# Memory tokens loaded in the Z stage, own-row groups three units apart, and value projections cut in two halves, in an eight-core fp32 decoder step

## The chip, the cores and the metric

The kernel runs on all 8 cores of one Trainium2 chip; the cores do not talk to each other. The metric is the device time of the slowest core in microseconds. Each core owns 64 of the 512 prompt rows plus one sample row.

## The reference, cut to what matters

```
u = rmsnorm(h); [z | xBC | dt | pool_in | gate_ssd | gate_pool] = u @ w_in
SSD branch: conv(4) and SiLU on xBC -> x, B, C; dt = softplus(dt + bias)
  S_t = exp(dt_t A) S_(t-1) + dt_t x_t B_t^T ;  y_t = S_t C_t + D x_t
  y = grouped_rmsnorm(y * silu(z)) @ w_ssd_proj
pool branch: windowed means minus the token, a linear map per group
merged = sigmoid(gate_ssd) * ssd + sigmoid(gate_pool) * pool;  x += merged @ w_o
K, V = mem @ w_xk, mem @ w_xv   (256 memory tokens, 4 heads of 256)
x += softmax(q K^T) V @ w_xo ;  x += relu(x @ w_up)^2 @ w_down
```

## The kernel before, in words

All weights are cut into 93 units of 1 MB, numbered u = 0 to 92. SyncE loads them in order into a ring of five slots (nine from unit 61 on): the load of unit u waits until the unit that had its slot has been used. ScalarE copies each unit to a rounded part `w_hi` (`split_hi`, L388, a ring of three), VectorE computes the rest `w_lo` (`split_lo`, L399), both two units ahead of TensorE, which multiplies high by high, high by low and low by high. So every unit passes DMA, ScalarE, VectorE, TensorE, and each engine's program is one fixed list in which these splits stand between all other work. An engine that waits in its list holds back every split behind it.

The units, as this text calls them: B, C and x (0 to 11, with the convolution), z0 to z7 (12 to 19), pu0 to pu3 (20 to 23), ga0 to ga3 (24 to 27), gb0 to gb3 (28 to 31), pw (32), then keys K0, K1, K2, the eight units of `w_ssd_proj` (SSD), K3, four of `w_o` (O), values V0 and V1, four of `w_xq` (Q), V2, V3, four of `w_xo`, 16 up, 16 down. A stream unit (`stream`, L754) is 24 matmuls with 512 columns; a key unit (`keys`, L877) or value unit (`values`, L892) is 48 with 256 columns, about twice as long. Keys and values need the memory tokens, loaded as `mem_raw` by GpSimd's queue and split into `mem_hi` (ScalarE, L1153) and `mem_lo` (GpSimd, L556).

Between the stream units from z5 on stand the core's own rows, in four groups of heads. For each group: TensorE forms decay sums (`own_weights`, L783), ScalarE takes their exponential, VectorE multiplies dt into x (L1432) and the mask into the exponential (L1434, `mw`), TensorE multiplies one unit later (`own_outputs`, L793, L795, L799), and VectorE finishes y and the state (`own_finish`, L1442 to L1451). `OWN_W` says after which units the sums stand. The sample row's state goes in four steps (`STATE_AT`): ScalarE scales (L1120), VectorE updates and reads (L1459, L1465). `xs_own` holds the own rows of x, copied from PSUM by ScalarE (L1051).

After O, VectorE adds the result to the residual (`residual`, L1562), TensorE transposes the rows (`turn_rows`, L917), and VectorE and ScalarE make the operand of Q from them. The merge before O goes the same way (`ga`, L1545 and L1548). `keep_warm` (L911) is a matmul without a use. The sample's cached keys and values (`ks_t`, `vs_tok`, 1 MB each) come through GpSimd's queue.

## Time and profile before

| | |
|---|---|
| three runs | 534.42 us median, 533.43 to 535.54 |
| the profiled execution | 535.33 us, span of its slowest core 533.4 us |
| spans of the eight cores | 524.5 to 533.4 us |
| TensorE matmuls busy | 487.3 us, 91% of the span |
| VectorE busy | 385.0 us, 72% |
| ScalarE busy | 278.9 us, 52% |
| GpSimd busy | 33.9 us, 6% |
| HBM read | 105.39 MB |

The trace is that of the slowest core. Busy times overlap between engines; what counts is where TensorE stands idle or at half clock. In the rows below, L numbers are lines of the kernel before.

### The profile page before, as it was taken

How to read it: one execution, taken by the hardware profiler on the slowest of the kernel's cores; microseconds unless marked ns; L12 is line 12 of the kernel's file. 1: busy time of each engine (PE TensorE's matmuls, PEld its weight loads, DVE VectorE, ACT ScalarE, POOL GpSimd, SP SyncE). 2: the span in 40 equal slices, each digit the busy share in tenths (PEclk: the TensorE clock that was granted, in tenths of full speed). 3: DMA queues.
4: the chain of work that ended last, by engine and by line, in shares of the span. 5: the costliest groups of instructions: out<-in, count | busy, mean ns of one | idle time of the engine just before them, and what ended most of it. 6: DMA issues, size and time to landing. Idle time of an engine off the chain costs nothing.

```text
span 533.4 us, 6906 instructions; the slowest of 8 cores (524.5 to 533.4 us)
## 1 busy us (share of the span) xinstructions
PE 487.3 (91%) x2856; PEld 361.9 (68%) x2856; DVE 385.0 (72%) x421; ACT 278.9 (52%) x321; POOL 33.9 (6%) x52
## 2 busy tenths in 40 slices
PE   6889799799999999879984899899799999999994
PEld 6889699798989765434553885659477555555552
DVE  0989728978585895987983767767551479999883
ACT  2945625534242575604574645565552468777661
POOL 0010000000000305220003000010000000000000
PEclk9789969999999999959998799999999999999998
DMA  7940602222222378767999249979967899999920
GB/s 196 326 163 10 228 0 83 81 80 80 79 80 80 113 245 252 236 158 203 235 307 319 92 181 301 342 255 312 352 217 229 273 333 340 351 346 345 347 116 20
DMA packets 17097, 110.78 MB, mean 208 GB/s; under 512 B 2050, under 2 KB 2322, under 8 KB 4650
## 3 DMA queue, kind: packets, MB, share of 16 engines
q1 hardware_dynamic: 14189, 99.91, 57.0%
q0 software_dynamic: 1792, 8.46, 4.8%
q10 hardware_dynamic: 1085, 1.97, 1.6%
q8 instruction: 22, 0.36, 0.3%
q14 instruction: 9, 0.07, 0.0%
HBM read 105.39 MB, written 4.95 MB: 207 GB/s over the span
## 4 chain that ended last, share of the span: by engine, by line
PE 68%; DVE 13%; DMA 9%; ACT 5%; issue 3%; POOL 0%; ACTq 0%; DVEq 0%; POOLq 0%
PE pair L754 30%; PE pair L657 15%; DVE w_lo L399 5%; PE pair L877 5%; DMA w_raw<-in_weights 4%; PE pair L892 3%; PE aux L684 3%; DMA mem_raw<-in_mem_t 3%; DVE hbuf L1330 2%; ACT w_hi L388 2%; DMA dtw<-in_w_dt 2%; PE pair L615 2%; PE aux L673 2%; PE pair L960 1%; PE aux L946 1%
## 5 line engine op out<-in xcount | busy, mean ns | idle before, releaser
L399 DVE TENSOR_TENSOR w_lo<-w_raw,w_hi 128x2048 fp32r<-128x2048 f32 x76 | 176.3, 2325 | 52.4 <-ACT w_hi L388 51.8
L388 ACT ACTIVATE w_hi<-w_raw 128x2048 fp32r<-128x2048 f32 x76 | 145.1, 1910 | 51.4 <-PE pair L754 26.0
L657 PE MATMUL pair<-u_hi,w_hi 128*128 128x258 f32 x288 | 61.0, 294 | 1.8 <-DVEq L1321 1.8
L657 PE MATMUL pair<-u_hi,w_lo 128*128 128x258 f32 x288 | 59.3, 288 | 0.0
L657 PE MATMUL pair<-u_lo,w_hi 128*128 128x258 f32 x288 | 59.2, 288 | 0.0
L657 PEld LDWEIGHTS pair<-u_hi,w_hi 128*128 128x128 f32 x288 | 45.8, 195 | 3.8 <-issue 3.5
L1330 DVE SCALAR_TENSOR_TENSOR hbuf<-cbuf,params,hbuf 128x512 f32<-128x512 f32 x60 | 44.9, 748 | 3.0 <-ACT hbuf L1033 0.9
L657 PEld LDWEIGHTS pair<-u_hi,w_lo 128*128 128x128 f32 x288 | 46.1, 195 | 0.0
L657 PEld LDWEIGHTS pair<-u_lo,w_hi 128*128 128x128 f32 x288 | 45.9, 195 | 0.0
L399 DVE TENSOR_TENSOR more_lo<-more_raw,w_hi 128x2048 fp32r<-128x2048 f32 x16 | 36.4, 2290 | 5.4 <-ACT w_hi L388 5.1
L754 PE MATMUL pair<-w_hi,act_hi 128*66 128x512 f32 x112 | 36.0, 403 | 3.0 <-DVE w_lo L399 3.0
L388 ACT ACTIVATE w_hi<-more_raw 128x2048 fp32r<-128x2048 f32 x16 | 30.7, 1916 | 10.6 <-PE pair L754 10.6
L754 PE MATMUL pair<-w_hi,act_lo 128*66 128x512 f32 x112 | 35.7, 401 | 0.0
L1039 ACT ACTIVATE tbuf<-hbuf 128x512 f32<-128x512 f32 (+1 forms) x24 | 13.7, 570 | 36.0 <-DVE hbuf L1330 36.0
L877 PE MATMUL pair<-mem_hi,w_hi 128*128 128x256 f32 x64 | 19.2, 301 | 10.9 <-DVE w_lo L399 10.9
L754 PE MATMUL pair<-w_hi,u_hi 128*66 128x512 f32 (+1 forms) x80 | 26.9, 418 | 0.0
L1318 DVE TENSOR_TENSOR cbuf<-pair,rstd_w 128x516 f32<-128x516 f32 x20 | 13.8, 691 | 17.2 <-PE pair L657 17.0
L754 PE MATMUL pair<-w_hi,u_lo 128*66 128x512 f32 (+1 forms) x80 | 25.8, 405 | 0.0
L754 PE MATMUL pair<-w_lo,u_hi 128*66 128x512 f32 (+1 forms) x80 | 25.8, 405 | 0.0
L754 PE MATMUL pair<-w_lo,act_hi 128*66 128x512 f32 x80 | 25.3, 398 | 0.0
L754 PEld LDWEIGHTS pair<-w_hi,act_hi 128*66 128x66 f32 x112 | 14.9, 138 | 14.8 <-DVE w_lo L399 3.1
L1032 ACT ACTIVATE edge<-cbuf 128x4 f32<-128x4 f32 x20 | 4.1, 204 | 38.3 <-DVE cbuf L1318 38.3
(309 smaller groups left out, 887.7 us busy)
## 6 DMA issues: line engine op xcount, KB each, us to landing
w_raw<-in_weights SPq DMA_DIRECT2D x76, 1024.0 KB, 8.8
more_raw<-in_weights SPq DMA_DIRECT2D x16, 1024.0 KB, 10.0
x_raw<-in_x_t SPq DMA_DIRECT2D x4, 516.0 KB, 12.4
w_raw<-in_weights SPq DMA_DIRECT2D x2, 512.0 KB, 11.5
s_state<-in_state POOLq DMA_DIRECT2D x4, 256.0 KB, 4.3
out_state_new<-s_state POOLq DMA_DIRECT2D x4, 256.0 KB, 7.8
out_state_end<-s_fin ACTq DMA_DIRECT2D x4, 256.0 KB, 8.9
mem_raw<-in_mem_t POOLq DMA_DIRECT2D x1, 1024.0 KB, 14.4
```

What stands on the lines that cost most here:

```text
L388: nc.scalar.activation(w_hi[:, u % HRING, :], raw_slots[slot_of(u)], ACT.Copy).then_inc(hi_ready, 1)
L399: eng.tensor_tensor(lo_slots[slot_of(u)], raw_slots[slot_of(u)], w_hi[:, u % HRING, :].bitcast(F32), ALU.subtract).then_inc(lo_p if u in L ...
L615: last = nc.tensor.matmul(pairs[k_pair][:, h, 0:HALF], w, x[:, k, h * HALF:(h + 1) * HALF], start=(k == 0 and n == 0), stop=(k == KT - 1 a ...
L657: last = nc.tensor.matmul(pairs[k_pair][:, h, 0:HALF], w, act[:, k, h * HALF:(h + 1) * HALF], start=(k == 0 and n == 0), stop=(k == KT - 1 ...
L673: nc.tensor.transpose(aux[0:m, t % 2, n * P:(n + 1) * P], src[:, c:c + m], ident)
L684: last = nc.tensor.matmul(aux[:, 3, :], b_tok[0:m, g, n, :], xdd[0:m, n, g * GW:(g + 1) * GW], start=(n == 0), stop=(n == 3))
L754: ins = nc.tensor.matmul(out, x[:, k, :], w[:, cols[h]], start=(first and i == 0 and n == 0), stop=(last_unit and i == 1 and n == 2))
L877: last = nc.tensor.matmul(pairs[k_pair][:, j, 0:MEM], w, m[:, k, :], start=(k == 0 and n == 0), stop=(k == KT - 1 and n == 2))
L892: last = nc.tensor.matmul(pairs[k_pair][:, j, 0:XD], m, w, start=(k == 0 and n == 0), stop=(k == KT - 1 and n == 2))
L1039: nc.scalar.activation(tbuf[t % 2][:, 0:n], hbuf[t % 2][:, 0:n], ACT.Tanh).then_inc(tanh_done, 1)
L1318: nc.vector.tensor_tensor(halves(cbuf[t % 2][:, TAPS - 1:TAPS - 1 + COLS]), pairs[k_pair][:, :, 0:HALF], halves(rstd_w[:]), ALU.mult).then ...
L1330: ins = nc.vector.scalar_tensor_tensor(out=h, in0=src[:, k:k + n], scalar=params[:, w:w + 1], in1=h, op0=ALU.mult, op1=ALU.add)
```

## The change: what it does

1. **Memory tokens.** The load of `mem_raw` is issued by GpSimd in the z units instead of in gb; its high part stands on ScalarE's list at ga0 (`MEM_AT`, after the copy of `pu`), its low part on VectorE's at ga1 instead of GpSimd's. To have the room, `y_all` gets a buffer of its own, several tiles change place, and the area for GpSimd's DMA descriptors is halved.
2. **Groups.** Own-row sums follow z5, pu0, pu3 and ga2 instead of z5, pu0, pu2 and ga0; state steps stand at pu0, pu3, ga2, gb1 instead of z6, pu0, ga2, gb0. The pooled rows move from ga3 to gb1, the sample row's y from gb1 to gb3.
3. **Units.** K3 comes before SSD and V0 takes its place ahead of O. V0, V1 and V2 are cut in two halves with the transposes between them (`values(v, 0)`, transposes, `values(v, 1)`), where before a whole unit stood ahead of the transposes; two `keep_warm` matmuls ahead of O go.
4. **Own rows' x.** ScalarE copies x from PSUM twice, scaled by dt and by D per head of 64 columns (four small activations for each tile of 128 columns instead of one). VectorE loses the two multiplications per group that did this, and one small one.
5. **Loads.** The caches `ks_t` and `vs_tok` wait for the first SSD unit and y instead of the last O unit, but stand in GpSimd's list behind the zeroing that waits for the transposes of `ga`. In the up stage SyncE no longer waits for the keys' store.

```diff
-U_SSD = U_PW + 4
+U_SSD = U_PW + 5
 U_O = U_SSD + 9
-U_Q = U_O + 6
+U_Q = U_O + 5
...
-U_K = (U_PW + 1, U_PW + 2, U_PW + 3, U_O - 1)
-U_V = (U_Q - 2, U_Q - 1, U_XO - 2, U_XO - 1)
-
-OWN_W = (U_Z + 5, U_Z + 8, U_Z + 10, U_Z + 12)
-STATE_AT = (U_Z + 6, U_Z + 8, U_Z + 14, U_Z + 16)
-U_POOLED, U_YS = U_GA + 3, U_GB + 1
+U_K = (U_PW + 1, U_PW + 2, U_PW + 3, U_PW + 4)
+U_V = (U_O - 1, U_Q - 1, U_XO - 2, U_XO - 1)
+
+OWN_W = (U_Z + 5, U_Z + 8, U_Z + 11, U_Z + 14)
+STATE_AT = (U_Z + 8, U_Z + 11, U_Z + 14, U_Z + 17)
+MEM_AT = U_Z + 12
+U_POOLED, U_YS = U_GB + 1, U_GB + 3
...
-        xs_own = at("xs_own", [OWN, D_INNER], r_s + 16384)
+        xdt_own = at("xdt_own", [OWN, D_INNER], r_s + 16384)
...
-        mem_raw = at("mem_raw", [P, KT, MEM], r_t)
-        mem_lo = at("mem_lo", [P, KT, MEM], r_t, R32)
-        mem_hi = at("mem_hi", [P, KT, MEM], r_t + 8192, R32)
...
+        y_all = const("y_all", [R, D_INNER])
...
                 if u == U_UP + 1:
-                    sp.wait_ge(k_out, 16)
-                if u == U_UP + 2:
+                    sp.wait_ge(step_done, steps_to(U_V[3]))
+                if u == U_UP + 3:
                     sp.wait_ge(pv_mm, 1)
-                if u == U_UP + 3:
                     sp.wait_ge(v_out, 16)
...
+            pool.dma_start(mem_raw[:], a["mem_t"]).then_inc(mem_in, 16)
             own_to_end(2)
             store_state(0)
             own_prepare(3)
+            own_to_end(3)
...
-            pool.wait_ge(y_ready, GROUPS)
-            pool.wait_ge(end_ready, GROUPS)
-            pool.dma_start(mem_raw[:], a["mem_t"]).then_inc(mem_in, 16)
-            pool.wait_ge(st_read, GROUPS)
-            nc.gpsimd.tensor_tensor(y_s[:, :, 0], y_s[:, :, 0], tmp_s[:, 0:XT], ALU.add).then_inc(ys_ready, 1)
-            split_lo(nc.gpsimd, U_PW - 1)
-            pool.wait_ge(mem_hi_s, 1)
-            nc.gpsimd.tensor_tensor(mem_lo[:], mem_raw[:], mem_hi[:].bitcast(F32), ALU.subtract).then_inc(mem_lo_s, 1)
...
-            pool.wait_ge(step_done, steps_to(U_V[0] - 1))
+            pool.wait_ge(step_done, steps_to(U_SSD))
+            pool.wait_ge(y_ready, GROUPS)
             pool.dma_start(ks_t[:], a["keys_t"]).then_inc(cache_in, 16)
             pool.dma_start(vs_tok[:], a["values"]).then_inc(cache_in, 16)
...
             keys(0)
             keys(1)
+            keys(2)
 
             pe.wait_ge(yn_ready, 1)
             pe.wait_ge(ys_row, 1)
             for f in range(XT):
                 last = nc.tensor.transpose(aux[:, f // 4, f % 4 * R:(f % 4 + 1) * R], y_all[:, f * P:(f + 1) * P], ident[0:R, 0:R])
             last.then_inc(yt_mm, 1)
-            keys(2)
+            keys(3)
             pe.wait_ge(yt_lo_s, 1)
             job(U_SSD, (yt_hi, yt_lo), "ssd", units=8)
...
-            keys(3)
+            values(0, 0)
             pe.wait_ge(m_ready, 1)
             turn_rows(ga, 0, m_mm)
-            keep_warm(3, 2)
+            values(0, 1)
             job(U_O, act_parts[0], "o", halves_ready=(m_lo, 1))
 
 
-            values(0)
+            values(1, 0)
             pe.wait_ge(x_res, 1)
             turn_rows(x_own, 1, x_mm)
-            values(1)
+            values(1, 1)
             job(U_Q, act_parts[1], "q", halves_ready=(x_lo, 1))
...
-                    nc.scalar.activation(xs_own[:, (t - T_X) * P:(t - T_X + 1) * P], own, ACT.Copy).then_inc(own_copied, 1)
+                    act.wait_ge(dt_ready, 1)
+                    for h in range(2 * (t - T_X), 2 * (t - T_X) + 2):
+                        src = own[:, h % 2 * HD:(h % 2 + 1) * HD]
+                        nc.scalar.activation(xdt_own[:, h * HD:(h + 1) * HD], src, ACT.Copy, scale=dtk[0:OWN, 0, 4, h:h + 1])
+                        last = nc.scalar.activation(y_all[0:OWN, h * HD:(h + 1) * HD], src, ACT.Copy,
+                                                    scale=params[0:OWN, C_DSR + h:C_DSR + h + 1])
+                    last.then_inc(own_copied, 1)
...
+                if u == MEM_AT:
+                    act.wait_ge(mem_in, 16)
+                    nc.scalar.activation(mem_hi[:], mem_raw[:], ACT.Copy).then_inc(mem_hi_s, 1)
+                if u == U_PW:
+                    gate(gb[:], "gb", U_PW - 1, gb_ready)
+                    act.wait_ge(gb_ready, 1)
+                    act.sem_inc(pair_free[pair_of("gb")[0]], 1)
...
+            values_out(0)
+            for u in range(U_O, U_V[1] + 1):
                 split_hi(act, u + AHEAD)
 
...
-                dve.wait_ge(own_copied, turn_index(TILES))
-                nc.vector.tensor_tensor(heads(xdt[g % 2][:]), xs, by_head(dtk[0:OWN, 0, 4, hd]), ALU.mult)
...
-                nc.vector.tensor_tensor(heads(xdt[g % 2][:]), heads(xs_own[:, g * GW:(g + 1) * GW]),
-                                        by_head(params[0:OWN, C_DSR + g * HPG:C_DSR + (g + 1) * HPG]), ALU.mult)
-                chain(nc.vector.tensor_tensor(heads(y), heads(aux[0:OWN, 3, :]), by_head(own_ecs[:, hd]), ALU.mult))
-                chain(nc.vector.tensor_tensor(y, y, xdt[g % 2][:], ALU.add))
+                dve.wait_ge(own_copied, turn_index(TILES))
+                nc.vector.tensor_tensor(heads(y_new[g % 2][:]), heads(aux[0:OWN, 3, :]), by_head(own_ecs[:, hd]), ALU.mult)
                 nc.vector.tensor_tensor(y, y, aux[0:OWN, 2, :], ALU.add).then_inc(y_ready, 1)
+                dve.wait_ge(y_ready, g + 1)
+                chain(nc.vector.tensor_tensor(y, y, y_new[g % 2][:], ALU.add))
...
+                if u == MEM_AT + 1:
+                    dve.wait_ge(mem_hi_s, 1)
+                    nc.vector.tensor_tensor(mem_lo[:], mem_raw[:], mem_hi[:].bitcast(F32), ALU.subtract).then_inc(mem_lo_s, 1)
...
-            residual("o", U_V[0] - 1, 0)
-            split_lo(nc.vector, U_V[0] + AHEAD)
+            residual("o", U_V[1] - 1, 0)
+            split_lo(nc.vector, U_V[1] + AHEAD)
             residual_parts(0, C_GX)
...
-    nc = bacc.Bacc("TRN2", target_bir_lowering=False, num_devices=CORES)
+    nc = bacc.Bacc("TRN2", target_bir_lowering=False, num_devices=CORES, dynamic_dma_scratch_size=8192)
```

How the lists change at three places. VectorE, from the mask product of the third group of own rows (`mw_115`) to that of the fourth (`mw_116`), before:

```order
L1434 TENSOR_TENSOR mw_115<-mw_115,cbm 64x512
L399 TENSOR_TENSOR w_lo<-w_raw,w_hi 128x2048 x2
L1442 TENSOR_TENSOR xdt_117<-xs_own,params 64x512
L1444 TENSOR_TENSOR y_all<-aux,own_ecs 64x512
L1445 TENSOR_TENSOR y_all<-y_all,xdt_117 64x512
L1446 TENSOR_TENSOR y_all<-y_all,aux 64x512
L1449 TENSOR_TENSOR s_fin<-s_86,own_dec 128x512
L1451 TENSOR_TENSOR s_fin<-s_fin,aux 128x512
L1432 TENSOR_TENSOR xdt_118<-xs_own,dtk 64x512
L1434 TENSOR_TENSOR mw_116<-mw_116,cbm 64x512
```

and of the change:

```order
L1437 TENSOR_TENSOR mw_115<-mw_115,cbm 64x512
L400 TENSOR_TENSOR w_lo<-w_raw,w_hi 128x2048 x2
L1446 TENSOR_TENSOR y_new_117<-aux,own_ecs 64x512
L1447 TENSOR_TENSOR y_all<-y_all,aux 64x512
L1449 TENSOR_TENSOR y_all<-y_all,y_new_117 64x512
L1452 TENSOR_TENSOR s_fin<-s_85,own_dec 128x512
L1454 TENSOR_TENSOR s_fin<-s_fin,aux 128x512
L1523 TENSOR_TENSOR mem_lo<-mem_raw,mem_hi 128x2048
L400 TENSOR_TENSOR w_lo<-w_raw,w_hi 128x2048
L1462 SCALAR_TENSOR_TENSOR s_state_69<-bc_s,xdt_s,s_state_69 128x128 x4
L1468 SCALAR_TENSOR_TENSOR s_outer,y_s<-s_state_69,bc_s 128x128 x4
L1437 TENSOR_TENSOR mw_116<-mw_116,cbm 64x512
```

Two x products are gone; the low part of the memory tokens, one more split and a state step now stand ahead of the fourth group's mask product.

GpSimd, from the decay operand of the third group (`seg_rhs_113`) on, before:

```order
L512 TENSOR_TENSOR seg_rhs_113<-consts,dtk 64x512
L519 TENSOR_TENSOR xend_119<-xs_own,own_end 64x512
L506 DMA out_state_new<-s_state_70 128x512
...
L506 DMA out_state_new<-s_state_70 128x512
L506 DMA out_state_new<-s_state_71 128x512
L551 DMA mem_raw<-in_mem_t 128x2048
```

and of the change:

```order
L513 TENSOR_TENSOR seg_rhs_113<-consts,dtk 64x512
L537 DMA mem_raw<-in_mem_t 128x2048
L520 TENSOR_TENSOR xend_119<-xdt_own,own_end 64x512
L507 DMA out_state_new<-s_state_69 128x512
```

The load moved ahead of every store of the sample's state.

TensorE at the merge, the end of K3, the transposes and the start of O before:

```order
L877 MATMUL pair<-mem_hi,w_lo 128x256
L917 MATMUL aux<-consts,ga 128x66 x8
L911 MATMUL aux<-consts,ones 128x512 x2
L754 MATMUL pair<-w_hi,act_hi 66x512 x2
```

and of the change, where 24 matmuls of V0 stand ahead of the transposes and 24 behind:

```order
L891 MATMUL pair<-w_hi,mem_lo 128x256
L918 MATMUL aux<-consts,ga 128x66 x8
L891 MATMUL pair<-w_hi,mem_hi 128x256
...
L891 MATMUL pair<-w_hi,mem_lo 128x256
L750 MATMUL pair<-w_hi,act_hi 66x512 x2
```

Half a unit now covers the time until `ga` is ready, where a whole one did.

## Rows read from the trace of the kernel before

**Rows 1.** TensorE's waits: line, waited for, us in total, times, longest.

```profile
PE pair L877 <- DVE w_lo L399: 10.9, 2, 10.2
PE aux L793 <- DVE mw L1434: 4.8, 1, 4.8
...
PE pair L754 <- DVE w_lo L399: 3.7, 4, 2.6
PE aux L673 <- ACT xs_own L1051: 2.7, 1, 2.7
...
PE aux L826 <- POOL y_s L553: 1.5, 1, 1.5
```

**Rows 2.** Stretches: us; busy of PE, PEld, DVE, ACT, POOL; clock, DMA share, GB/s.

```profile
230.10:241.30 11.20, 11.17 (x33) 5.54 (x33) 8.37 (x8) 0.00 (x0) 2.51 (x4) 0.50 0.48 149
...
295.70:299.30 3.60, 3.56 (x16) 3.56 (x17) 3.56 (x4) 3.57 (x4) 0.55 (x1) 0.50 0.13 49
...
383.70:388.30 4.60, 4.56 (x14) 2.71 (x15) 3.39 (x2) 2.56 (x2) 0.00 (x0) 0.63 1.00 338
```

**Rows 3.** Critical chain, 245 to 253 us: start, us, what.

```profile
245.34 1.07 PE aux L793 x16
...
248.46 2.93 PE pair L754 x12
```

**Rows 4.** VectorE in order of time around the second group: start, us, operation.

```profile
223.31 2.42 DVE L399 TENSOR_TENSOR w_lo<-w_raw,w_hi 128x2048 fp32r<-128x2048 f32 x1
225.65 1.21 DVE L1474 SCALAR_TENSOR_TENSOR zt<-zt,pair 66x1024 f32<-66x1024 f32 x1
226.78 1.13 DVE L1459 SCALAR_TENSOR_TENSOR s_state<-bc_s,xdt_s,s_state 128x128 f32<-128x128 f32 x4
...
229.40 0.68 DVE L1434 TENSOR_TENSOR mw<-mw,cbm 64x512 f32<-64x512 f32 x1
```

**Rows 5.** ScalarE's z gate in the same stretch.

```profile
221.66 1.10 ACT L1102 ACTIVATE zt<-pair,stats 66x1024 f32<-66x1024 f32 x1
```

**Rows 6.** VectorE's finish of the third group, first operation and the one behind.

```profile
249.59 0.68 DVE L1442 TENSOR_TENSOR xdt<-xs_own,params 64x512 f32<-64x512 f32 x1
...
253.53 0.67 DVE L1432 TENSOR_TENSOR xdt<-xs_own,dtk 64x512 f32<-64x512 f32 x1
```

**Rows 7.** GpSimd's decay operand of the third group, its start.

```profile
222.44 1.13 POOL L512 TENSOR_TENSOR seg_rhs<-consts,dtk 64x512 f32<-64x512 f32 x1 [5.04 <-PE aux L783]
```

**Rows 8.** GpSimd's issue of the memory tokens, and ScalarE when they land.

```profile
272.57 0.54 POOL L551 DMA_DIRECT2D mem_raw<-in_mem_t  x1
...
287.04 1.91 ACT L1153 ACTIVATE mem_hi<-mem_raw 128x2048 fp32r<-128x2048 f32 x1 [8.04 <-DMA mem_raw<-in_mem_t]
```

**Rows 9.** Critical chain: K3, the warming matmuls, O, V0.

```profile
340.77 6.03 PE pair L877 x48
...
347.30 1.77 PE aux L911 x4
349.07 11.09 PE pair L754 x48
360.16 5.75 PE pair L892 x48
```

**Rows 10.** VectorE at the merge, the last product.

```profile
345.00 1.22 DVE L1548 TENSOR_TENSOR ga<-ga,gb 66x1024 f32<-66x1024 f32 x1
```

**Rows 11.** GpSimd's issues of the second gain row and of the cache.

```profile
349.28 0.53 POOL L570 DMA_DIRECT2D row_gain<-in_norm_final  x1
360.46 0.58 POOL L573 DMA_DIRECT2D ks_t<-in_keys_t  x1 [10.64 <-PE pair L754]
```

**Rows 12.** ScalarE's splits of Q2 and Q3, and what they waited for.

```profile
373.82 1.92 ACT L388 ACTIVATE w_hi<-w_raw 128x2048 fp32r<-128x2048 f32 x1 [0.99 <-DMA w_raw<-in_weights]
379.45 1.91 ACT L388 ACTIVATE w_hi<-w_raw 128x2048 fp32r<-128x2048 f32 x1 [3.71 <-DMA w_raw<-in_weights]
```

**Rows 13.** ScalarE's groups between 160 and 210 us: busy us, mean ns.

```profile
L1051 ACT ACTIVATE xs_own<-aux 64x128 f32<-64x128 f32 x7 | 1.8, 259 | 2.2 <-PE aux L674 2.2
```

More of the change, by code:

```diff
@@ L559, in _ @@
             pool.dma_start(o["pool_rows"], pu[:]).then_inc(pu_out, 16)
+            store_state(3)
+            pool.wait_ge(st_read, GROUPS)
+            nc.gpsimd.tensor_tensor(y_s[:, :, 0], y_s[:, :, 0], tmp_s[:, 0:XT], ALU.add).then_inc(ys_ready, 1)
             pool.wait_ge(pool_mm, 1)
@@ L879, in keys, with values @@
                 last.then_inc(step_done, 1)
-            def values(v):
+            def values(v, j):
                 u = U_V[v]
-                wait_parts(pe, u)
                 k_pair, freed = pair_of(f"v{v}")
-                pe.wait_ge(pair_free[k_pair], freed)
-                for j in range(2):
-                    for k in range(KT):
-                        hi, lo = (w[:, slot, k * 256:(k + 1) * 256] for w, slot in ((w_hi, u % HRING), (w_lo, u % RING)))
-                        mh, ml = (m[:, k, j * P:(j + 1) * P] for m in (mem_hi, mem_lo))
-                        for n, (m, w) in enumerate(((mh, hi), (mh, lo), (ml, hi))):
-                            last = nc.tensor.matmul(pairs[k_pair][:, j, 0:XD], m, w, start=(k == 0 and n == 0),
-                                                    stop=(k == KT - 1 and n == 2))
-                last.then_inc(step_done, 1)
+                if j == 0:
+                    wait_parts(pe, u)
+                    pe.wait_ge(pair_free[k_pair], freed)
+                for k in range(KT):
+                    hi, lo = (w[:, slot, k * 256:(k + 1) * 256] for w, slot in ((w_hi, u % HRING), (w_lo, u % RING)))
+                    mh, ml = (m[:, k, j * P:(j + 1) * P] for m in (mem_hi, mem_lo))
+                    for n, (m, w) in enumerate(((mh, hi), (mh, lo), (ml, hi))):
+                        last = nc.tensor.matmul(pairs[k_pair][:, j, 0:XD], m, w, start=(k == 0 and n == 0),
+                                                stop=(k == KT - 1 and n == 2))
+                if j == 1:
+                    last.then_inc(step_done, 1)
             keys(0)
             keys(1)
+            keys(2)
             pe.wait_ge(yn_ready, 1)
@@ L948, in _ @@
             last.then_inc(sc_mm, 1)
-            values(3)
+            values(3, 0)
+            values(3, 1)
             pe.wait_ge(sc_exp, 1)
@@ L1479, in minus @@
                 nc.vector.tensor_tensor(eight(lo), bank, eight(hi).bitcast(F32), ALU.subtract).then_inc(signal, 1)
-            for u in range(U_Z, U_PW + 1):
+            for u in range(U_Z, U_SSD):
                 n = u - U_Z
@@ L1487, in _ @@
                     own_weights(g)
-                if u == U_PW:
+                if u == U_K[3]:
+                    dve.wait_ge(yt_mm, 1)
+                    for b in range(4):
+                        last = nc.vector.tensor_tensor(y_t[:, 4 * b:4 * b + 4, :], aux[:, b, 0:4 * R].rearrange("p (k r) -> p k r", r=R),
+                                                       params[:, C_SSD + 4 * b:C_SSD + 4 * b + 4].unsqueeze(2).to_broadcast([P, 4, R]), ALU.mult)
+                    last.then_inc(yt_t, 1)
+                if u == U_PW + 1:
                     k_pair, _ = pair_of("pw")
@@ L1553, in _ @@
                                                in1=four(act_parts[0][0], b).bitcast(F32), op0=ALU.mult, op1=ALU.subtract).then_inc(m_lo, 1)
[L1554 removed]
+            for u in range(U_O, U_V[1]):
                 split_lo(nc.vector, u + AHEAD)
```

90 lines of the change are left out of this document (37 added, 53 removed).

## The prediction, made before the change was run

> **What bounds the kernel now.** I read TensorE's waits first, since its matmuls are busy for 91% of the span. The reader is to see which waits the change touches: 10.2 us on the low part of a key unit, 4.8 on the mask product `mw`, 3.7 on the low parts of stream units (the longest 2.6), 2.7 on `xs_own` and 1.5 on `y_s` [rows 1]. Then I read what the clock granted behind those waits, in the busy times by stretch. After the wait on `mw` the whole stretch from 230.1 to 241.3 runs at clock 0.50; after K0's wait 3.6 us do; Q's worst stretch has 0.63 in 4.6 us [rows 2]. So a stop costs its own length and then a stretch at 1.2 instead of 2.4 GHz. Last I read the chain of work for the full-clock prices: a stream unit 2.93 us, and from the start of `own_outputs` to the unit behind it 3.1 [rows 3]. The 11.2 us at half clock hold 2.0 of outputs, two stream units and one set of decay sums; at full clock that is about 6.0, so 5.2 were lost.
>
> The sum is made against the profiled execution, 535.3 us, which is 0.9 above the median of the three runs. Gains are positive.
>
> **A, the x copies: −0.4.** ScalarE's copy of one tile took 0.26 us [rows 13]; it becomes four of half the width. If they cost by width, the four are 0.5, and if by instruction, 1.0. Only the last tile's copies stand on TensorE's path, at the 2.7 us wait on `xs_own`; they add 0.2 to 0.7, I take 0.4. The others lie in ScalarE's idle time (busy 52%). If that cover were gone, 16 tiles times 0.4 would be 6 us.
>
> **B, the second group: +8.3.** Before, VectorE came to this `mw` at 229.4, behind a split, the z gate, a state step from 226.78 to 228.8 and the dt product [rows 4]. After, there is one state step fewer ahead (2.0), and each group's finish and dt product is a product shorter (0.6 each, from 228.8 to 229.4 [rows 4]). VectorE can't start earlier than ScalarE's z gate lets it: that ends at 221.66 + 1.10 = 222.8 [rows 5]. From there 1.1 for the gate, 2.0 for the state step and 0.6 for `mw` give 226.6. TensorE arrives at 225.3, so 1.3 of the 4.8 stay, and I count 0.3 more for the third group. The half clock goes, since what stays is a quarter of the stop that brought it: 3.1 + 5.2.
>
> **C, the fourth group: −8.4.** This wait is new. TensorE would go 226.6 → outputs 3.1 → two units of 2.93 → sums 1.0 → ga0 2.93, so it starts the third outputs at about 239.8, then 3.1, three units and sums: 252.5. VectorE meanwhile has ahead of `mw` what the second of the order listings shows. It starts when ScalarE has split ga3's weights; ahead of this on ScalarE stand the copy of `pu` and now the high part of the memory tokens, 1.91 [rows 8]. I put that at 243.8. Then 2.2 for a split, 3.35 for the finish (3.94 before, from 249.59 to 253.53 [rows 6], less one product), 2.2 for the low part of the memory (the shape of a split, [rows 4]), 2.2 for another split, 2.0 for the state step and 0.6: 256.3. Wait 3.8 to 3.9. In the profile a 4.8 us stop was followed by 5.2 us of lost clock, so for 3.9 I take 4.5; the bounds are 0 and 5.2. Together 0 (if VectorE is 4 us ahead of my count) to 9.1. The tokens themselves come in time: their load takes 287.04 − 272.57 = 14.5 us [rows 8] and is now issued behind the third group's decay operand, at 223.6 [rows 7], so it lands about 238, when ScalarE is still busy with what is ahead of it.
>
> **D, the sample row: +1.5.** Its y stands two units later, which covers the 1.5 us wait on `y_s` [rows 1].
>
> **E, the keys: +11.8.** K0 waited 10.2 because the tokens were issued at 272.57 and landed at 287.0, and both parts came after [rows 8]. Nothing of this is left, since `mem_lo` is ready 30 us before K0. The half clock behind it goes too: 3.6 us at 0.50 are 1.8, of which I count 1.6 [rows 2]. If the tokens came late after all, K0 is no later than now.
>
> **G, the merge: −0.75.** `ga` was ready at 345.00 + 1.22 = 346.2 [rows 10], 5.4 us after K3's start at 340.77 [rows 9]. Now half of V0, 5.75 / 2 = 2.9, covers these 5.4: a wait of 2.5. The `keep_warm` matmuls, 1.77 [rows 9], go.
>
> **H, O to Q: −7.5.** The residual's result takes about the same time as the merge's, and V1's half covers 2.9 again. In addition the 2 MB of caches now fly beside O's stream. Before, the first was issued at 360.46, when O was done, though GpSimd was free from 349.28 on [rows 11]; now it goes at the latter place. A price for it: with the caches in flight, the splits of Q2 and Q3 stood 379.45 − 373.82 = 5.6 us apart, both waiting for their weights [rows 12], where TensorE needs 11.09 / 4 = 2.8 each [rows 9]. Let V0 start at 0. `ga` is ready at 5.4, its transposes end at 5.9, GpSimd issues the caches 2.5 behind their start (349.28 − 346.80 before), at about 8, and V0's second half ends at 8.8, which frees the slot for the last unit ahead of Q0's. At 5.6 apart that one lands at 14.4 and Q0's at 20; if a third unit is caught too, Q0's lands at 8.4 + 3 × 5.6 = 25.2. I take 22. VectorE has Q0's split ahead of the residual: 1.9 on ScalarE, 2.3 and 1.2 on VectorE make it 27.4. TensorE has ended V1's first half at 8.8 + 11.1 + 2.9 = 22.8: a wait of 4.6. Behind it the low part of x, which a whole value unit covered, has half a one over it and a split of 2.3 ahead of it; I take the missing half, 2.9. Bounds: 2, if the caches do no harm, and 15.5, if every unit of O lands at 5.6 us and both stops bring half clock.
> The Trainium skill ("DMA: Bandwidth & Descriptors", section "Issuing engines are not separate DMA queues") says that loads issued by different engines go to the same DMA engines and interleave. By that rule the caches take the stream's share, and the 5.6 us agree; a queue of their own would make H −2.
>
> **I, Q: +4.35.** With the caches gone from there, Q2 and Q3 don't wait: 2.58 of the waits on low parts [rows 1], and 4.53 us for a unit that takes 2.76, 1.77 [rows 2].
>
> The rest (up and down, GpSimd's smaller descriptor area, the values' other order around the scores) I count at nothing: TensorE is the bound there and its lists hold the same matmuls. Their cover is the lead of SyncE's ring over TensorE; gone, one late landing would cost the 2.6 us of the longest wait on a stream unit's low part [rows 1].
>
> Sum: −0.4 + 8.3 − 8.4 + 1.5 + 11.8 − 0.75 − 7.5 + 4.35 = 8.9. So 526.4 for the profiled execution, and 0.9 less, **525.5**, at the median. The measurement can tell 0.5%, 2.7 us, from no change.
>
> **The rivals.**
> 1. *The fourth group doesn't stop TensorE.* For it: VectorE was busy for only 8.37 of the 11.2 us behind the second group [rows 2], so it can have caught up. Against it: the listing has a whole low part of memory more. C falls to 0 to −2, or only the clock stays full. Gain 13 to 17: 517.5 to 521.5.
> 2. *The caches harm O more than I count.* For it: O has four stream units in a row, 2.8 us each, and the ring's slots give no more lead than that. Against it: value units take twice a stream unit's time and let loads catch up. H is −11 to −15.5, the gain 1 to 5: 529.5 to 533.5.
> 3. *Slower: TensorE's clock falls at the two cuts.* Each cut makes a stop (2.5 and 4.6) where the whole unit and `keep_warm` made none. If the clock falls to half there as it did behind `mw`, each costs up to 5.2 more, 10.4, against the 8.9 gained: 1.5 slower than before, 535.9. It decides from 8.9 us of lost clock on. Against it: both stops are shorter than the 4.8 us one, and TensorE came to that one from the separate small pieces of the sums and outputs, to these from dense value matmuls.
> 4. *The change doesn't move the memory tokens' landing* since the Z stage's DMA is fuller (share 1.16 ahead of the stop [rows 2]). K0's term falls to half: about 531.5.
>
> **How the numbers follow.** The forecast case (522.5 to 529) has 0.46, the first rival 0.22, the second 0.17, the fourth 0.05, the third 0.10. I take 525.5, the likeliest. The range is 517 to 533; outside lie the third rival, the extremes of the first and second. Faster by over 2.7 us (below 531.7) are the forecast, the first, two thirds of the second and most of the fourth: 0.82. Same: the rest of the second and a part of the third, 0.10. Slower: 0.08.
>
> **What would show each step.** In TensorE's waits: no wait of keys on low parts (E), `mw` at most 1.5 in the second group and about 4 at the fourth with clock 0.50 behind it (B, C), none on `y_s` (D), a wait on `ga` of 2.5 (G), on `x_own` of 4 to 5 and on `x_lo` near 3 with loads late (H), none in Q (I). In the busy times the 64 x 64 copies at 0.12 to 0.25 us (A). I am wrong if `mw` of the fourth group isn't waited for, if caches land without delaying any unit, or if a clock of 0.50 stands behind a cut.

## The result and the profile after

The changed kernel took 536.23 us, median of 20 runs, the kernel before 534.25 us in 20 runs beside it: a ratio of 1.0032 with a 95% interval of 1.0018 to 1.0046. Instead of the 9 us forecast to be gained, 1.7 were lost by the ratio (2.0 by the medians). The profiled execution took 535.53 us. In the profiles of e16 and e17 below, the granted clock is 0.81 in stretches without a stop ahead of them, long ones on one die and one of 15 us on the other, so what is read of them from K0 on is read from the latter's cores. Its spans, in the view of the cores, are wider apart than before:

```profile
core 0: 522.5 us, clock 0.957
...
core 3: 533.7 us, clock 0.946
...
core 6: 522.8 us, clock 0.957
```

TensorE's waits of core 3, the slowest, in the columns of [rows 1]:

```profile
PE aux L792 <- DVE mw L1437: 7.1, 3, 4.0
PE pair L891 <- DVE w_lo L400: 6.5, 2, 6.0
...
PE aux L669 <- ACT y_all L1058: 3.3, 1, 3.3
PE aux L918 <- DVE ga L1552: 2.2, 1, 2.2
```

K0's 10.2 us and the wait on `y_s` are gone. In their place stand two more waits on `mw`, one of V1 (6.0) and one on `ga`. The stretches behind them, in the columns of [rows 2], the last two those of the merge and of V1:

```profile
230.20:240.40 10.20, 10.12 (x31) 5.29 (x32) 8.41 (x8) 0.95 (x1) 1.22 (x1) 0.52 0.42 159
...
264.60:274.50 9.90, 9.80 (x30) 4.86 (x31) 7.70 (x8) 2.91 (x2) 0.20 (x1) 0.51 0.56 229
345.90:349.40 3.50, 3.50 (x22) 3.50 (x22) 2.64 (x3) 0.78 (x2) 2.61 (x6) 0.51 0.21 87
366.40:373.20 6.80, 5.25 (x24) 5.25 (x25) 5.37 (x4) 3.83 (x2) 0.00 (x0) 0.50 0.99 382
```

Before, core 3 had half clock in three stretches behind the x units [rows 2]; now it has it in these four and in a fifth at 104 us. VectorE around the second group, to be laid beside [rows 4]:

```profile
225.01 1.21 DVE L1477 SCALAR_TENSOR_TENSOR zt<-zt,pair 66x1024 f32<-66x1024 f32 x1
226.14 1.13 DVE L1462 SCALAR_TENSOR_TENSOR s_state<-bc_s,xdt_s,s_state 128x128 f32<-128x128 f32 x4
...
227.74 1.67 DVE L1468 SCALAR_TENSOR_TENSOR s_outer<-s_state,bc_s 128x128 f32<-128x128 f32 x1
...
229.55 0.68 DVE L1437 TENSOR_TENSOR mw<-mw,cbm 64x512 f32<-64x512 f32 x1
```

and GpSimd in the same stretch:

```profile
227.57 0.60 POOL L507 DMA_DIRECT2D out_state_new<-s_state  x1 [7.63 <-DVE s_state L1462]
228.19 1.05 POOL L513 TENSOR_TENSOR seg_rhs<-consts,dtk 64x512 f32<-64x512 f32 x1
```

One read of the state took 1.67 instead of 0.29 us. By the profile, in which GpSimd's spans are rough, it began ahead of GpSimd's product and ended with it, at 229.4 and 229.2. All eight cores show a read of 1.67 us there. The product stood behind the store in GpSimd's list, and the store waits for VectorE's state update, so the two always meet.

The table puts all eight cores side by side: starts of TensorE's groups in the timeline, medians over the cores, in us. Between own outputs there are two units each in the kernel before and in e12 and three in all others, from own 4 to K0 seven and five; the first two and the last two columns hold the same work everywhere, matmuls without a use aside. A stream unit is 12 matmuls of 512 columns, as [rows 3] show, not 24; that is why the 48 of 256 columns in a value unit take twice as long.

| kernel | to the first sums | to own 2 | own 2 to 3 | own 3 to 4 | own 4 to K0 | K0 to scores | to the end |
|---|---|---|---|---|---|---|---|
| before | 207.3 | 21.6 | 15.0 | 10.0 | 39.7 | 97.4 | 138.3 |
| changed | 209.9 | 19.5 | 16.3 | 16.8 | 27.0 | 101.3 | 138.3 |
| e2 | 210.4 | 18.2 | 13.2 | 16.8 | 26.6 | 102.8 | 138.3 |
| e5 | 209.4 | 19.5 | 13.1 | 16.8 | 22.6 | 103.7 | 138.3 |
| e9 | 208.1 | 18.2 | 13.1 | 14.6 | 23.5 | 103.6 | 138.3 |
| e12 (before, filled) | 208.8 | 21.6 | 10.4 | 11.1 | 40.6 | 94.9 | 138.3 |
| e15 | 208.7 | 18.2 | 13.1 | 14.6 | 23.5 | 98.1 | 138.3 |

The changed kernel starts its first sums 2.6 us later, K0 3.7 earlier (290.0 against 293.7), and loses 3.9 between K0 and the scores.

### The profile page after: what moved, and what is told of

It reads as the page before. It is cut to its first block, busy times and chain, and to the rows that moved or that the text cites. A ratio compares the mean times of both kernels' runs of the same rounds, so it can differ in the third digit from the quotient of the medians.

```text
span 533.7 us, 6961 instructions; the slowest of 8 cores (522.5 to 533.7 us)
## 1 busy us (share of the span) xinstructions
PE 491.2 (92%) x2852; PEld 365.1 (68%) x2852; DVE 380.6 (71%) x413; ACT 289.7 (54%) x369; POOL 32.3 (6%) x51
## 3 DMA queue, kind: packets, MB, share of 16 engines
q10 hardware_dynamic: 1085, 1.97, 1.1%
## 4 chain that ended last, share of the span: by engine, by line
PE 71%; DVE 15%; DMA 6%; ACT 6%; issue 2%; ACTq 0%; DVEq 0%
PE pair L750 31%; PE pair L653 12%; PE pair L891 5%; PE pair L876 4%; DVE w_lo L400 4%; DMA w_raw<-in_weights 4%; DVE hbuf L1338 4%; PE aux L680 3%; ACT w_hi L389 2%; PE pair L611 2%; DMA dtw<-in_w_dt 2%; PE aux L669 1%; PE pair L963 1%; PE aux L948 1%; ACT hbuf L1036 1%
## 5 line engine op out<-in xcount | busy, mean ns | idle before, releaser
L400 DVE TENSOR_TENSOR w_lo<-w_raw,w_hi 128x2048 fp32r<-128x2048 f32 x76 | 173.4, 2289 | 64.8 <-ACT w_hi L389 64.1
L389 ACT ACTIVATE w_hi<-more_raw 128x2048 fp32r<-128x2048 f32 x16 | 30.7, 1917 | 10.6 <-PE pair L750 10.6
L891 PE MATMUL pair<-w_hi,mem_hi 128*128 128x256 f32 x64 | 20.5, 320 | 6.5 <-DVE w_lo L400 6.5
L750 PEld LDWEIGHTS pair<-w_hi,act_lo 128*66 128x66 f32 x112 | 15.3, 136 | 10.6
## 6 DMA issues: line engine op xcount, KB each, us to landing
more_raw<-in_weights SPq DMA_DIRECT2D x16, 1024.0 KB, 11.2
```

The costliest lines, as they stand in the source:

```text
L389: nc.scalar.activation(w_hi[:, u % HRING, :], raw_slots[slot_of(u)], ACT.Copy).then_inc(hi_ready, 1)
L400: eng.tensor_tensor(lo_slots[slot_of(u)], raw_slots[slot_of(u)], w_hi[:, u % HRING, :].bitcast(F32), ALU.subtract).then_inc(lo_p if u in L ...
L750: ins = nc.tensor.matmul(out, x[:, k, :], w[:, cols[h]], start=(first and i == 0 and n == 0), stop=(last_unit and i == 1 and n == 2))
L891: last = nc.tensor.matmul(pairs[k_pair][:, j, 0:XD], m, w, start=(k == 0 and n == 0), stop=(k == KT - 1 and n == 2))
```

## The experiments

Ratios are to the kernel before, run on the same chip; the changed kernel has 1.0032 (1.0018 to 1.0046).

**e1, the x copies undone.**

```diff
-for h in range(2 * (t - T_X), 2 * (t - T_X) + 2):
-    ...
+nc.scalar.activation(xs_own[:, (t - T_X) * P:(t - T_X + 1) * P], own, ACT.Copy)
```

> The changed kernel with part 4 undone: ScalarE copies own rows' x once per tile as before, VectorE multiplies by dt and by D as before (two products more per group of heads). Theory (the four small copies hold TensorE at tile 16 for 3.3 us where one held it for 2.7, and the longer stop brings 3.4 us of half clock at 103 us on five of the eight cores): that wait returns to 2.7 us, the half clock at 103 us is gone from most cores, the first decay sums start at about 208 instead of 210.7 us, and the whole is 1 to 2.5 us shorter than the changed kernel (534 to 535) if the two more products per group (1.2 us on VectorE ahead of each mask product) cost less than that; they should make the waits on mw about 0.6 us longer each. Rival (the front was late in that execution by chance of the clock): first sums at 210 us again, and the whole is the same or slower than the changed kernel, since only VectorE's products come back.

Ratio 1.0066 (1.0047 to 1.0085). The theory fell: undoing part 4 loses 0.3%. The first sums came 1.7 us earlier, but the stretches of VectorE's products grew by 1.6, 1.2 and 0.6 us. The stop at 99 us was 2.74 us again, and two cores had half clock behind it all the same.

**e2, GpSimd's product ahead of the store.**

```diff
-            store_state(0)
             own_prepare(3)
+            store_state(0)
```

> The changed kernel, but on GpSimd the decay operand of the fourth group stands ahead of the first state store instead of behind it. Theory (in the changed kernel this product ran at 228.2 to 229.2 us and one of VectorE's accumulating state reads took 1.67 instead of 0.29 us beside it, on all eight cores, so the mask product of the second group came 1.4 us late): all state reads take 0.29 us, the wait on mw of the second group is 1.4 instead of 2.8 us, and the half clock behind it (10.2 us) shrinks or goes; gain 1.4 us if the clock still falls, up to 6 if it does not. Rival (the slow read is VectorE's own, or the product now slows the split or the gate as much): wait 2.8 us again and the time is that of the changed kernel, 536.

Ratio 0.9972 (0.9957 to 0.9987), 0.6% below the changed kernel by exchanging two lines. On core 0 the product now starts at 222.11, and the last read and `mw` follow without a gap:

```profile
225.44 0.29 DVE L1468 SCALAR_TENSOR_TENSOR s_outer<-s_state,bc_s 128x128 f32<-128x128 f32 x1
225.66 0.68 DVE L1437 TENSOR_TENSOR mw<-mw,cbm 64x512 f32<-64x512 f32 x1
```

The wait is 1.4 us, where the prediction had 1.3, and half clock stands behind it on three cores instead of eight.

**e3, the low part of the memory tokens later.**

```diff
-if u == MEM_AT + 1:
+if u == U_Z + 15:
```

> The changed kernel, but VectorE computes the low part of the memory tokens two units later, behind the mask product of the fourth group. Theory (the new stop at the fourth group is VectorE's list, and this operation is 2.2 us of it): the wait of 4.0 us falls to 1.8 us; if the half clock of 10.2 us behind it goes with it the whole is 2.2 + 5.1 = 7.3 us shorter (529), if the clock falls on a stop of this length too only about 2 us (534). K0 still has no wait, its operands being ready 15 us ahead. Rival (the wait is for something else, such as ScalarE's split of the last unit or its weights' landing): the wait stays near 4 us and so does the time.

Ratio 0.9999 (0.9976 to 1.0023). The fourth group's wait fell from 4.0 to 1.8 us on six cores, by just the operation moved (2.4 and 3.7 us on the other two). All cores kept 6.8 us or more of half clock behind it, so only the short gain came. Core 3's row in TensorE's timeline:

```profile
260.33 1.14 PE L792 MATMUL aux<-xdt_own,mw 64*64 64x64 f32 x16 [1.76 <-DVE mw L1437]
```

**e4, the caches' loads behind O.**

```diff
-pool.wait_ge(step_done, steps_to(U_SSD))
-pool.wait_ge(y_ready, GROUPS)
+pool.wait_ge(step_done, steps_to(U_V[1] - 1))
```

> The changed kernel, but GpSimd's loads of the caches wait for the last O unit as before. Theory (2 MB of caches run ahead of the weights of V1 on the DMA engines, so V1 waits 6.0 us on its low part on the slowest core and a half clock of 3.4 to 6.8 us follows): that wait is under 1 us, the stretch from O's start to Q's start is 21 to 22 us on all cores instead of 21.5 to 27, but Q's waits of before come back (2.6 us and 1.8 us of clock on some cores). Net 2 to 4 us shorter than the changed kernel, 532 to 534. Rival (the caches are not the cause, the ring slot that V0 frees late behind its own stop is): V1 waits 4 us or more again and the time is 536 or, with Q's waits, 538.

Ratio 1.0011 (0.9990 to 1.0032), inconclusive on the whole, clear by stretch: O to Q 19.0 instead of 24.0 us, Q to the scores 23.4 instead of 18.9. The loss moved, to waits of 2.2 to 3.8 us for V2's weights, and the 2 to 4 us expected did not come.

**e5, the two stops filled.**

```diff
 def own_outputs(g):
+    n_warm = {1: 3, 3: 4}.get(g, 0)
+    if n_warm:
+        pe.wait_ge(y_ready, g)
+        for _ in range(n_warm):
+            nc.tensor.matmul(aux[:, 2, :], ones[:], consts[:, 0:512], start=True, stop=True)
     pe.wait_ge(mw_ready, g + 1)
```

> The changed kernel with matmuls without a use put into the two stops of TensorE ahead of own_outputs: three ahead of the second group's, four ahead of the fourth's, 0.88 us each at full clock as keep_warm's are. Theory (behind each stop the clock falls to 1.2 GHz for 6.8 to 10.2 us, which costs 3.4 to 5 us more than the stop, whatever its length from 1.8 us on): the stops' own length stays (2.8 and 4.0 us from arrival to the first own matmul), but no half clock stands behind the second and fourth groups, and the whole is 6 to 9 us shorter than the changed kernel (527 to 530). Rival (the half clock comes from the pieces with few columns themselves, the sums and outputs, or from elsewhere on the chip): half clock at 230 and 264 us as before, time 536 to 537, since nothing is won and 0.5 us of filler overhangs.

Ratio 0.9933 (0.9896 to 0.9970). TensorE's timeline of core 0: the fill, then the same outputs at the same point after it, at full speed (1.14 instead of 1.97 us). The profile has two records for each of these matmuls, so three are x6:

```profile
227.38 2.73 PE L788 MATMUL aux<-consts,ones 128*128 128x512 f32 x6
230.35 1.14 PE L797 MATMUL aux<-xdt_own,mw 64*64 64x64 f32 x16 [0.23 <-DVE mw L1442]
```

and the busy times of the stretch behind it:

```profile
232.00:242.00 10.00, 10.00 (x38) 5.14 (x37) 9.40 (x13) 4.79 (x7) 1.97 (x1) 1.00 0.69 230
```

The waits are what they were, the half clock is gone from all cores at both places. That took 3.2 and 4.4 us out of the two stretches; 2.4 of them came back between K0 and the scores.

**e6, e2 and e3 together.**

> The changed kernel with both moves: GpSimd's decay operand ahead of the state store, and the low part of the memory tokens behind the fourth group's mask product. Theory (the two stops are separate sums): waits on mw 1.4 us at the second group and 1.8 us at the fourth, the gains of the two single runs add up, 0.6% and 0.3% below the changed kernel each, so about 531.5 where the changed kernel has 536. Rival (the time goes to the next stop, as V1's weights then come later against TensorE, which is earlier): the stretch from O to Q gets 2 to 3 us longer and the time is 533 to 534, no better than the first move alone.

Ratio 0.9911 (0.9876 to 0.9946): the gains add up and a little more, since five of the eight cores now keep full clock at both stops. K0 to the scores is 100.7 us.

**e7, V0 whole between O and Q.**

```diff
-U_V = (U_O - 1, U_Q - 1, ...)
+U_V = (U_Q - 2, U_Q - 1, ...)
-values(0, 0)
 pe.wait_ge(m_ready, 1)
 turn_rows(ga, 0, m_mm)
-values(0, 1)
+keep_warm(3, 2)
```

> The changed kernel, but V0 stands whole between O and Q again, V1 whole behind the transposes, and the warming matmuls are back ahead of O; K3 stays ahead of SSD. Theory (a value unit takes twice the time of a stream unit for the same bytes, and taking one away from between O and Q is what left the loads no time to catch up beside the caches): V1's and Q's waits for weights all but vanish, from O's start to the scores it takes 41 to 44 us where the changed kernel took 43 with one value unit less; but the wait for ga ahead of O has no cover, 5.4 us with its half clock. Whole: 1 us better to 3 us worse than the changed kernel, 535 to 539. Rival (the loads are late for another reason, the caches' early place alone): V1 or Q still wait 4 us or more and the time is 540 or more.

Ratio 1.0087 (1.0056 to 1.0119). Four cores passed O, V0 and V1 with next to no wait (24 us), the other four took 27 to 30; `ga` uncovered cost 5.3 to 6.4 us and half clock.

**e8, V0 whole ahead of the merge.**

```diff
 values(0, 0)
+values(0, 1)
 pe.wait_ge(m_ready, 1)
 turn_rows(ga, 0, m_mm)
-values(0, 1)
+keep_warm(3, 2)
```

> The changed kernel, but V0 is not cut: all 48 matmuls, then the transposes of ga, then the two warming matmuls, then O. Theory (the cut put a stop of 2.2 us and a half clock of 3.4 us there for the 1.77 us of warming it saved): no wait for ga, no half clock at 341 to 346 us; from the transposes of ga to O 2.2 us instead of 5.0, of which 2.9 are V0's half moved ahead; together 0.5 to 2 us shorter than the changed kernel, 534 to 535.5. V0's slot of the ring is free 0.5 us earlier too, so V1 waits no longer than now. Rival (the low part of the merge is now late behind the transposes, since only 1.8 us of filler cover it): a new wait of 1 to 2 us ahead of O and no gain.

Ratio 1.0035 (1.0009 to 1.0060): no gain, but not by the rival. SSD's start to O's start was 2.0 us shorter and without half clock. It was given back one stop later, where TensorE waited 6.8 us for the residual (core 1):

```profile
369.82 1.14 PE L918 MATMUL aux<-consts,x_own 66*128 66x66 f32 x8 [6.82 <-DVE x_own L1567]
```

**e9, three fills with both moves** (three matmuls at 99 us, one at the second group, two at the fourth).

> The changed kernel with GpSimd's decay operand ahead of the state store, the low part of the memory tokens two units later, and matmuls without a use in the three stops: three ahead of the transposes of the second x tile at 99 us, one ahead of the second group's outputs, two ahead of the fourth's. Theory (a stop of 1.4 to 3.3 us costs its length and then 3.4 to 10.2 us at half clock, and the four small ScalarE copies turned the stop at 99 us into such a one): no half clock between 90 and 290 us on any core, the fourth group's outputs no later than 257 us on the slowest core, K0 at 278 to 281 us on all cores, and the whole 0.5% or more below the two moves without filler (ratio to the kernel before 0.983 to 0.988, 525 to 528). Rival (the half clock at 103 us follows the 24 dense matmuls and not the stop, and the slowest core is set from O on): half clock at 103 us on most cores again and a ratio of 0.990 to 0.993.

Ratio 0.9850 (0.9820 to 0.9880). No core has half clock between 90 and 290 us; K0 starts at 277.9.

**e10, the same with the caches late.**

> The kernel of the run before it with GpSimd's cache loads behind the last O unit, as in the kernel before the change. Theory (the caches cost 5 us wherever they stand between O and the scores, since from V0's end on the weights' loads are what TensorE waits for): O's start to Q's start 19 instead of 24 us, Q's start to the scores 23.4 instead of 18.8, and the whole within 0.3% of the run before it. Rival (the early place is a loss of its own): 2 to 4 us faster than the run before it.

Ratio 0.9857 (0.9825 to 0.9890): the same.

**e11, the same as e9 with fills at the cuts.**

```diff
 values(0, 0)
+keep_warm(3, 2)
 pe.wait_ge(m_ready, 1)
...
+keep_warm(3, 3)
 values(1, 0)
```

> The same kernel with three fills, and two more of them at the cuts: two matmuls between V0's first half and the transposes of ga, three ahead of V1. Theory (the half clock at the cuts is a cost of its own, 1.7 us at V0 and 1.7 to 3.4 us at V1): no half clock between 335 and 375 us; at V0 that gives 1.7 us; but behind it TensorE waits for V1's and Q0's weights, so what V0 gives only lengthens that wait, and the time is the same to 2 us shorter than without them. Rival (TensorE's clock there delays the ring's slots and with them the loads, so the gain is passed on whole): 3 to 5 us shorter.

Ratio 0.9863 (0.9837 to 0.9890). The merge passed in 3.5 instead of 5.0 us on five cores, O to Q took 27.3 instead of 25.8: given back whole. So the clock at V0's cut costs nothing in the end. At V1 the fill did not do its work: the wait outlasted it and seven cores still had half clock there, so what that clock costs is not shown. The wait is for V1's weights (core 7):

```profile
357.96 0.58 PE L900 MATMUL pair<-w_hi,mem_hi 128*128 128x256 f32 x1 [4.15 <-DVE w_lo L400]
```

**e12, the kernel before, filled** (five matmuls at its second group, eleven ahead of K0).

> The kernel before the change with fillers in its own two stops: five matmuls without a use ahead of the second group's outputs (wait 4.8 us), eleven ahead of K0 (wait 10.2 us). Theory (behind both stops about 5.2 and 1.6 us go to half clock): those go, the stops stay, K0 at 288 to 290 instead of 292 to 296 us, and the whole is 5 to 7 us shorter than the kernel before (527.5 to 529.5, ratio 0.988 to 0.991). Then most of what the filled changed kernels gain is the clock's and not the change's. Rival (the low clock in the kernel before comes from the sums and outputs, not the stop): 534 to 536.

Ratio 0.9936 (0.9915 to 0.9957): 3.4 us, where 5 to 7 were expected. The second group's stretch fell from 15.0 to 10.4 us and K0 to the scores from 97.4 to 94.9. Core 4, around the second group and around K0:

```profile
231.00:242.00 11.00, 10.66 (x60) 5.69 (x59) 10.90 (x11) 3.46 (x3) 3.27 (x4) 1.00 0.50 114
280.00:300.00 20.00, 18.36 (x97) 12.75 (x96) 11.20 (x6) 12.76 (x16) 5.63 (x3) 1.00 0.65 220
```

A part came back, 1.1 and 0.9 us in the two next stretches, and the stop at 99 us, which nothing had touched, had half clock behind it on all eight cores. With two stops filled in each, the kernel before (0.9936) and the changed one (e5, 0.9933) take the same time, so what e5 gains on the kernel before is the clock's and not the change's.

**e13, the changed kernel in the old order of units** (V0, K3 and the cuts of V0 and V1 undone, caches early).

> The changed kernel with the order of the units of the kernel before: K0, K1, transposes of y, K2, SSD, K3, merge with its two warming matmuls, O, V0 whole, residual, V1 whole, Q. Memory tokens, groups, x copies and cache loads stay as changed. Theory (a key or value unit gives TensorE 5.8 us of work for 1 MB, and the new order took one of them out of the stretch from the merge to the scores, where the loads are what is waited for): from SSD's start to the scores 99 instead of 76 + 23 = 99.4 us less 4 of stops, that is 4 to 5 us shorter in sum with the keys counted (K0 to the scores 114 to 115 us where the changed kernel has 101.6 and 17.3 to K3, 118 in all), ratio to the kernel before 0.993 to 0.997. Rival (the stop at y, whose rows are ready two units later than in the kernel before, or the early caches take it back): K1's end to SSD 4 us longer, or Q waiting 4 us, and a ratio of 1.000 to 1.004, that of the changed kernel.

Ratio 1.0028 (1.0006 to 1.0051). The theory fell as stated. O to Q took 28.7 us, 5.4 above the kernel before, with a new wait for the residual (core 7):

```profile
370.19 1.14 PE L917 MATMUL aux<-consts,x_own 66*128 66x66 f32 x8 [4.16 <-DVE x_own L1569]
```

The transposes of `y` also waited, 1.9 to 5.3 us, as its last rows now come two units later.

**e14, e9 in the old order of units.**

> The kernel with the three fills, GpSimd's order and the later low part, with the order of the units of the kernel before. Theory (order of the units): 4 us and more below the three fills alone, since TensorE came early to the late weights there: ratio 0.972 to 0.979, 519 to 522. Rival (the loads bound the whole stretch from SSD on, in any order): ratio 0.983 to 0.987.

Ratio 0.9855 (0.9826 to 0.9884), that of e9, as the rival had it. Here too O to Q is long, 29.2 us. Core 5, waiting for the residual:

```profile
352.38 0.74 PE L926 MATMUL aux<-consts,x_own 66*128 66x66 f32 x8 [3.86 <-DVE x_own L1578]
```

**e15, e14 with the caches late.**

> The run before it with the cache loads behind O too, as in the kernel before. Theory (the caches cost their 2 MB where they stand, but behind O two value units follow, 11.5 us of work for 2 MB, which hide a part): 0 to 2 us below the run before it. Rival (Q's waits of the kernel before, 2 to 4 us, return in full): 1 to 3 us above it.

Ratio 0.9750 (0.9718 to 0.9782), 521.0 us, the best of all and 1.1% below e14. O to Q is 23.4 us, as in the kernel before, Q to the scores 21.0. The expected 0 to 2 us were 5. Core 4's longest wait in that stretch:

```profile
368.06 0.68 PE L753 MATMUL pair<-w_hi,act_hi 128*66 128x512 f32 x2 [1.86 <-DVE w_lo L400]
```

**e16, both put back in the changed kernel, nothing filled.**

> The changed kernel with the order of the units and the place of the cache loads of the kernel before, no filler. Theory (the two parts together cost what a run of either alone does not show, as either leaves the caches' 2 MB or the missing value unit in O's stretch): O's start to Q's start 23.3 us and from there to the scores 21 us on all cores, K0 to the scores 98 to 99.5 us where the changed kernel has 101.3, and a ratio to the kernel before of 0.994 to 0.999. Rival (the gain of e15 over e14 came from the filled stops upstream): K0 to the scores 101 us and more, ratio 1.001 to 1.004.

Ratio 0.9966 (0.9940 to 0.9991), as expected, and 0.7% below the changed kernel: that is what K3's and V0's place, the cuts of V0 and V1 and the early caches cost as a pair. O to Q takes 23.2 to 23.5 us; K0 to the scores, which holds the 15 us at 0.81, spreads from 94.6 to 102.3, so that expectation is not settled.

**e17, e15 with the old x copies** (and two and four matmuls in the second and fourth stop instead of one and two).

> The kernel e15 with the x copies of the kernel before, two and four fillers at the second and fourth group for the longer stops. Theory (with the clock held, part 4 costs 1.3 us at the front and saves VectorE a product or two ahead of each mask product, 1.6, 1.1 and 0.6 us on the three stretches between the own outputs): 1.5 to 2.5 us above e15, ratio 0.978 to 0.981. Rival (the shorter stops are hidden once the low part has moved): 0 to 1 us below e15.

Ratio 0.9839 (0.9799 to 0.9879), 0.9% above e15; more than expected. The three stretches are 1.5, 1.5 and 1.6 us longer. The expectation left out that VectorE's added products open a stop of 1.8 us at the third group, where nothing is filled in. Behind it three cores (1, 2 and 5) had half clock, which made their next stretch another 3.1 to 4.7 us longer; two of them are among the three slowest. Core 2:

```profile
239.63 1.81 PE L798 MATMUL aux<-xdt,mw 64*64 64x64 f32 x16 [1.81 <-DVE mw L1445]
239.90:250.10 10.20, 10.20 (x32) 4.83 (x30) 8.02 (x8) 2.26 (x2) 0.83 (x2) 0.50 0.71 203
```

Part 4 is a gain in both pairs (e1, e17); how large it is with this stop filled too is not shown.

## Why the prediction was wrong, step by step

**A, the x copies: mis-sized, −0.4 against −1.3 to −2.6.** The stop grew from 2.74 to 3.27 us, as worked out. But the copies were not hidden elsewhere: from that stop to the z units took 0.35 us more, the z units to the first sums 0.4 more. A copy of half the width took 0.30 us each, the whole one 0.26 [rows 13]. Four are 1.2 us, above the upper bound of 1.0 that goes by instruction; the small ones are also scaled, by a factor for each row, and no run separates that from the width. Whether the longer stop also brings half clock is open. Behind the stop of 2.7 us 11 of 24 cores had it, behind that of 3.3 us 54 of 80, and with the stop filled none of 48. So it takes the stop, but no run shows that the half microsecond decides it.

**B, the second group: the failed step, +8.3 against +3.5 (2.3 on core 3).** The second group's outputs came 2.1 us earlier after the first sums, and the stretch behind them lost 3.2 us (16.3 against 13.1 in e5) where it had lost 4.6 (15.0 against 10.4 in e12). Two assumptions broke. The list of VectorE was timed from its own rows, and GpSimd's list, which the change reorders too, was not laid beside it. Its product held one read for 1.4 us; e2 removes that and gives the 1.4 us wait that was predicted. And "the half clock goes, since what stays is a quarter of the stop" had no row behind it. What remained was 2.8 us, and all eight cores fell to 1.2 GHz, for 6.8 or 10.2 us; behind the 1.4 us of e2 three of eight cores still fell, behind the 1.8 us of e3's fourth group all eight.

**C, the fourth group: right, −8.4.** The wait was 3.97 us for 3.9, the clock 4.4 us by e5 for 4.5. The forecast start of the outputs, 256.3, was 264.7, as TensorE was 8 us later by then; the distance held. The first rival, that this stop would not come, is out.

**D and E, the sample row and the keys: right.** K0 waits for nothing. Own 4 to K0 is 12.7 us shorter for two units less (5.9 us) and with 4.4 us of C's clock in it: 11.2 us gained for the predicted 10.2 and 1.5. The clock behind K0, 1.7 us by e12 (K0 and K1 in 11.6 us for 13.3), went too. The fourth rival is out.

**G, the merge: mis-sized, −0.75 against −2.2.** The wait was 2.2 us for 2.5, but the term left out its clock: 1.5 us on seven of eight cores (5.0 us from the transposes to O, 3.5 on core 5, whose clock stayed). This is the third rival's mechanism, at less than a third of its price of 5.2. e11 shows that it costs nothing in the end, since the stop behind takes it up.

**H and I, O to the scores: near in their sum, wrong in place.** Predicted −7.5 and +4.35, a loss of 3.2; measured, with one value unit less, −6.5 and +2.1 on the median core, a loss of 4.4, and −8.5 and +4.3 on core 3, whose rows the forecast was read from. The unit that came late was not Q0's but V1's, because the ring's slot for it is free only when V0 is done, and the caches were issued just ahead. ScalarE's split of V1's weights waited for them. TensorE then waited 2.3 to 6.0 us for V1's low part, where the prediction had it wait for the residual, and seven cores had half clock behind that: on core 3 V1's first half took 5.4 instead of 3.1 us. The wait on `x_lo`, priced at 2.9, did not come:

```profile
363.66 1.91 ACT L389 ACTIVATE w_hi<-w_raw 128x2048 fp32r<-128x2048 f32 x1 [8.06 <-DMA w_raw<-in_weights]
367.24 1.92 ACT L389 ACTIVATE w_hi<-w_raw 128x2048 fp32r<-128x2048 f32 x1 [1.67 <-DMA w_raw<-in_weights]
```

SyncE issued V1's load at 350.87, when V0 was done. GpSimd had issued the caches at 349.24 and 349.80:

```profile
349.24 0.56 POOL L569 DMA_DIRECT2D ks_t<-in_keys_t  x1
349.80 0.54 POOL L570 DMA_DIRECT2D vs_tok<-in_values  x1
```
The Trainium skill ("DMA: Bandwidth & Descriptors", section "Issuing engines are not separate DMA queues") says that such loads run on the same engines and interleave; e14 and e15 agree, 29.2 against 23.4 us from O to Q by the place of the caches alone, in the old order of units. In the new order their place decides only which stretch waits, O to Q or Q to the scores, and the sum stays (e4, e10). Only with both parts undone does the loss go (e16). Neither part is the cause by itself.

**The sum.** 536.2 us lies above the range of 517 to 533. The terms were added as if each stop's gain reached the end. From K0 to the scores TensorE waits for loads, and the earlier it comes the longer it waits: of the 12.1 us that e9 gains up to K0 over the changed kernel, 2.3 went there; of the 8.0 of e5, 2.4. The slower outcome had a chance of 0.08 and the one within 0.5% had 0.10; the measured 0.3% is in the latter, and no rival alone leads to it. The third rival's 535.9 us is close to the measured 536.2 by luck: half clock did stand behind both cuts, which the prediction had named as a sign of being wrong, but it took 1.5 and 2.3 us there on core 3, not 10.4. The loss is B's shortfall (4.8 us), A's (up to 2.2), G's (1.5) and that of H and I (1.2), together 9.7 of the 10.6 us between the forecast gain and the loss.

## What to carry to other kernels

Price a stop of TensorE with the clock behind it, whatever is left of its length, until a run has shown that stops of that length keep the clock; a few matmuls without a use in the stop decide the question and often win (here 1% for seven of them). Where a change moves lists on two engines, lay them on one time axis: an elementwise product on GpSimd that waits for VectorE's result will run exactly beside VectorE's next steps. And ask of two parts that touch the same queue what they do together, since undoing either alone can show nothing while the pair costs 0.7%.
